# A state space scan on one core: each chunk's product of masked scores and inputs moved behind the next chunk's transposes

## The chip, the core and the metric

The kernel runs on one core of one Trainium2 chip. The metric is the device time of one execution in microseconds, lower is better. Five engines work side by side and meet only at semaphores: TensorE (PE in the profile; its weight loads are PEld), VectorE (DVE), ScalarE (ACT), GpSimd (POOL) and SyncE (SP, which here starts transfers). Each engine runs its own instructions strictly in the order in which they are written.

## The reference

The kernel computes one inference step of a hybrid decoder layer for a prompt of 1024 tokens and a sample group of 8 x 4 tokens. The change touches one mixer of it, a chunked state space scan (8 heads of 64, state size 64, chunks of 128 tokens), which is cut here to its core:

```python
acum = jnp.cumsum(dtc * A, axis=2)
seg = acum[:, :, :, None, :] - acum[:, :, None, :, :]
decay = jnp.exp(jnp.where(tril[None, None, :, :, None], seg, NEG))
cb = jnp.einsum('bcihn,bcjhn->bcijh', Cc, Bc) * decay * dtc[:, :, None]
y_diag = jnp.einsum('bcijh,bcjhp->bcihp', cb, xc)
w_end = jnp.exp(acum[:, :, -1:] - acum) * dtc
states = jnp.einsum('bcjhn,bcjh,bcjhp->bchpn', Bc, w_end, xc)
def step(h, inp):
    s_c, dec = inp
    return h * dec[:, :, None, None] + s_c, h
y_off = jnp.einsum('bcihn,bchpn,bcih->bcihp', Cc, h_in, jnp.exp(acum))
...
y = y.astype(xs.dtype) + lp['ssd_d'][:, None] * xs
y = rms_norm(y.reshape(B, T, SSD_INNER) * jax.nn.silu(z), lp['ssd_norm_g'])
```

## The kernel before

The kernel is a row of stages. Within a stage several *lanes* run beside each other, and a stage ends for all engines before the next one begins. A lane is a set of generators, one per engine; each `yield` ends a step. `together` (L128) spreads the steps of every lane evenly over a stretch of the stage that a number gives, sorts all steps by time, and so writes one fixed program for each engine. Nothing is reordered when the program runs.

The stage of the scan (`ssd`, L1399) has five lanes. The first is `Dense.lane`, 36 units of a large projection that has nothing to do with the scan: 8 matmuls of 352 columns each (L288), and one copy out of PSUM per unit, by ACT and DVE in turn (L308). It serves as filling for PE between the steps of the scan. `setup` prepares the coefficients. `front` has three steps a chunk and runs one chunk ahead of the scan: it convolves the inputs (DVE L1609 to L1615 for x, GpSimd the same lines for B and C), takes sigmoids on ACT (L1667 to L1671) and makes xs (L1689), xdt (L1694) and xw (L1695) on DVE. `scan` has five steps a chunk, for eight prompt chunks and a ninth with the sample tokens. `last` writes the states.

One chunk n of the scan goes through these lines:

- step 0: PE transposes B and C into the PSUM tile TS (L1725), which waits for the state update of chunk n - 1, since that one reads TS; ACT copies them out as bcT (L1772).
- step 1: PE makes the running sums R (L1733); DVE adds the mask (L1806); ACT takes the exponentials (L1777).
- step 2: PE makes the scores and the state's part of the output (L1743, L1752, for the sample chunk L1750); DVE multiplies the scores in (L1812, two instructions, one for each group of heads) and scales the state's part into y (L1814).
- step 3: PE makes the new state's increment (L1758); DVE updates the state (L1820, L1822).
- step 4: PE multiplies the masked scores E with xdt into the PSUM tile Y (L1766, 8 matmuls); DVE adds Y, the skip product and the gate (L1826, L1829, L1832); ACT squares and takes the root (L1782, L1784); DVE makes the normed output `yout` (L1834 to L1840).
- SP stores `yout` of chunk n in the second step of chunk n + 1 (L1852).

E, y and Y exist once; xdt, xw, skip, yout and bc exist twice, and z four times.

Of the kernel before, what the change touches and what calls it, by code (L numbers as in the profile page):

```python
# [19 lines left out]
ALU = mybir.AluOpType  # L20
ACT = mybir.ActivationFunctionType
# [10 lines left out]
TILES = [(t * P, P) for t in range(PT)] + [(SEQ, NS)]  # L32
# [8 lines left out]
SH, SP, SG, SN = 8, 64, 2, 64  # L41
SIN = SH * SP
# [8 lines left out]
EPS = 1e-6  # L51
# [1347 lines left out]
def ssd(nc, ins, outs, proj, y_b, ident, beside):  # L1399
# [3 lines left out]
    CH = PT  # L1403
    IDX = dict(dA=0, nac=8, eac=16, dt=24, wend=32, dec=40)
    NSM = 44
    with Stage(nc, "ssd") as st:
        x4 = st.sb("x4", [P, 2, SCONV, SCD])
        z = st.sb("z", [P, 4, SIN])
# [305 lines left out]

        front = Lane(3 * (CH + 1), None, front_act, front_dve, front_pool, front_sp)

        def pe_chunk(pe, n, slot, m, sample):
            pe.wait_ge(bc_made, n + 1)
            if n >= 1:
                pe.wait_ge(bc_copied, n)  # L1720
                pe.wait_ge(st_updated, n)
            else:
                pe.wait_ge(step_d, 12 + DB)
            for i in range(2):
                mm = pe.transpose(TS[:, i * P:i * P + m], bc[0:m, slot, i * P:(i + 1) * P], ident[0:m, 0:m])  # L1725
            mm.then_inc(bc_turned, 1)
            yield
            pe.wait_ge(cur_made, n + 1)
            if n >= 1:
                pe.wait_ge(seg_made, n * 2)  # L1730
            t = tri_s if sample else tri
            for h in range(SH):
                mm = pe.matmul(R[h // NH2][0:m, h % NH2, 0:m], cs(m, slot, "dA")[:, h:h + 1].broadcast_to([m, m]), t[:, :],  # L1733
                               start=True, stop=True)
                if h % NH2 == NH2 - 1:
                    mm.then_inc(r_made, 1)
            yield
            pe.wait_ge(bc_copied, n + 1)
            if n >= 1:
                pe.wait_ge(yo_read, n)  # L1740
            for g in range(SG):
                r = slice(g * SN, (g + 1) * SN)
                mm = pe.matmul(G[g][0:m, 0:m], bcT[r, 0, 0:m], bcT[r, 1, 0:m], start=True, stop=True)  # L1743
            if sample:
                pe.wait_ge(ctm_made, 2)
            for g in range(SG):
                r = slice(g * SN, (g + 1) * SN)
                if sample:
                    for b in range(DB):
                        mm = pe.matmul(G[g][0:m, 256:512], ctm[r, b, :], h0[r, b, :], start=(b == 0), stop=(b == DB - 1))  # L1750
                else:
                    mm = pe.matmul(G[g][0:m, 256:512], bcT[r, 1, 0:m], state[r, :], start=True, stop=True)  # L1752
            mm.then_inc(yo_made, 1)
            yield
            pe.wait_ge(x_made, n * 3 + 3)
            if not sample:
                for g in range(SG):
                    mm = pe.matmul(TS[g * SN:(g + 1) * SN, 256:512], bc[:, slot, g * SN:(g + 1) * SN],  # L1758
                                   xw[:, slot, g * NH2 * SP:(g + 1) * NH2 * SP], start=True, stop=True)
                mm.then_inc(st_made, 1)  # L1760
            yield
            pe.wait_ge(m_made, n * 2 + 2)
            if n >= 1:
                pe.wait_ge(y_steps, n * 3 - 2)
            for h in range(SH):
                mm = pe.matmul(Y[0:m, h * SP:(h + 1) * SP], E[0:m, h, 0:m], xdt[0:m, slot, h * SP:(h + 1) * SP], start=True, stop=True)  # L1766
            mm.then_inc(yd_made, 1)
            yield

        def act_chunk(act, n, slot, m, sample):  # L1770
            act.wait_ge(bc_turned, n + 1)
            act.copy(bcT[:, :, 0:m], TS[:, 0:2 * P].rearrange("p (i j) -> p i j", i=2)[:, :, 0:m]).then_inc(bc_copied, 1)  # L1772
            yield
            for g in range(SG):
                act.wait_ge(seg_made, n * 2 + g + 1)
                for h in range(g * NH2, (g + 1) * NH2):
                    act.activation(E[0:m, h, 0:m], E[0:m, h, 0:m], ACT.Exp, bias=cs(m, slot, "nac")[:, h:h + 1]).then_inc(exp_made, 1)  # L1777
            yield
            yield
            yield  # L1780
            act.wait_ge(y_steps, n * 3 + 3)
            act.activation(junk[0:m, :], y[0:m, :], ACT.Square, accum_out=ss[0:m, 0:1]).then_inc(squared, 1)  # L1782
            act.wait_ge(meaned, n + 1)
            act.activation(ss[0:m, 2:3], ss[0:m, 1:2], ACT.Sqrt).then_inc(rooted, 1)  # L1784
            yield

        def pool_chunk(pool, n, slot, m, sample):
# [10 lines left out]
            yield  # L1798
            yield

        def dve_chunk(dve, n, slot, m, sample):
            yield
            mask = (neg_s if sample else neg)[:, :].unsqueeze(1).broadcast_to([m, NH2, m])
            for g in range(SG):
# [16 lines left out]
                dve.wait_ge(decayed, n + 1)  # L1821
                dve.tensor_tensor(state[:, :], state[:, :], TS[:, 256:512], ALU.add).then_inc(st_updated, 1)  # L1822
            yield
            dve.wait_ge(yo_read, n + 1)
            dve.wait_ge(yd_made, n + 1)
            dve.tensor_tensor(y[0:m, :], y[0:m, :], Y[0:m, :], ALU.add).then_inc(y_steps, 1)  # L1826
            dve.wait_ge(y_steps, n * 3 + 1)
            dve.wait_ge(skip_made, n + 1)
            dve.tensor_tensor(y[0:m, :], y[0:m, :], skip[0:m, slot, :], ALU.add).then_inc(y_steps, 1)  # L1829
            dve.wait_ge(y_steps, n * 3 + 2)  # L1830
            dve.wait_ge(zs_made, n + 1)
            dve.tensor_tensor(y[0:m, :], y[0:m, :], z[0:m, n % 4, :], ALU.mult).then_inc(y_steps, 1)  # L1832
            dve.wait_ge(squared, n + 1)
            dve.tensor_scalar(ss[0:m, 1:2], ss[0:m, 0:1], 1.0 / SIN, EPS, ALU.mult, ALU.add).then_inc(meaned, 1)  # L1834
            dve.wait_ge(rooted, n + 1)
            dve.reciprocal(ss[0:m, 3:4], ss[0:m, 2:3]).then_inc(inverted, 1)
            dve.wait_ge(inverted, n + 1)
            if n >= 2:
                dve.wait_ge(stored[slot], s_count(n, slot))
            dve.scalar_tensor_tensor(yout[0:m, slot, :], y[0:m, :], ss[0:m, 3:4], gn[0:m, :], ALU.mult, ALU.mult).then_inc(normed, 1)  # L1840
            yield

        def s_count(n, slot):
            return 16 * (n // 2)
# [3 lines left out]
        def sp_program(sp):  # L1848
            def store(n):
                r0, m = TILES[n]  # L1850
                sp.wait_ge(normed, n + 1)
                sp.dma_start(y_b[r0:r0 + m, :], yout[0:m, n % 2, :]).then_inc(stored[n % 2], 16)  # L1852

            yield
            for n in range(CH + 1):
                yield
                if n >= 1:
                    store(n - 1)
                yield
                yield  # L1860
                yield
                yield
            store(CH)
            yield
            sp.wait_ge(stored[0], 16 * 5)
            sp.wait_ge(stored[1], 16 * 4)
# [2254 lines left out]
```

## Time and profile before

| | us |
|---|---|
| median of 3 executions | 3270.55 (3268.74 to 3283.62) |
| the profiled execution, whole | 3274.83 |
| its span in the trace | 3273.0 |
| PE busy in the span | 3015.6 (92%) |
| DVE busy | 1257.5 (38%) |
| ACT busy | 640.6 (20%) |

Busy shares are averages over all stages. The stage of the scan takes some 306 of the 3273 us, from about 1007 to 1313 us of the span; its eight prompt chunks lie between 1084 and 1267 us. PE's granted clock (PEclk) is given as a share of 2.4 GHz: 1.00 is that, 0.50 is 1.2 GHz, and a number between them is a mixture in that window. Matmuls of fp32 data appear in the trace as two records each, so 8 matmuls stand as x16.

### The profile page before, as it was taken

How to read it: one execution, taken by the hardware profiler on the slowest of the kernel's cores; microseconds unless marked ns; L12 is line 12 of the kernel's file. 1: busy time of each engine (PE TensorE's matmuls, PEld its weight loads, DVE VectorE, ACT ScalarE, POOL GpSimd, SP SyncE). 2: the span in 40 equal slices, each digit the busy share in tenths (PEclk: the TensorE clock that was granted, in tenths of full speed). 3: DMA queues.
4: the chain of work that ended last, by engine and by line, in shares of the span. 5: the costliest groups of instructions: out<-in, count | busy, mean ns of one | idle time of the engine just before them, and what ended most of it. 6: DMA issues, size and time to landing. Idle time of an engine off the chain costs nothing. (4 is left out here: it accounts for less than half of the span.)

```text
span 3273.0 us, 42944 instructions
## 1 busy us (share of the span) xinstructions
PE 3015.6 (92%) x15198; PEld 2004.1 (61%) x15198; DVE 1257.5 (38%) x2963; ACT 640.6 (20%) x1529; POOL 469.3 (14%) x351
## 2 busy tenths in 40 slices
PE   7999999989997899699899899899699999989998
PEld 5777777665555565454554565455488888874443
DVE  3111123225642675255555343133456656550000
ACT  2111000002220333233333221144311111110000
POOL 0001000004301432100000100011122332220000
PEclk8999999999998889899999999899799999999999
DMA  7544253428854432621110444200143333404010
GB/s 171 118 95 103 75 166 112 146 84 231 254 160 129 147 103 65 181 69 36 40 32 33 142 138 156 94 15 33 55 141 110 121 136 108 141 22 158 34 34 26
DMA packets 336639, 344.79 MB, mean 105 GB/s; under 512 B 60945, under 2 KB 305361, under 8 KB 335078
## 3 DMA queue, kind: packets, MB, share of 16 engines
q1 hardware_dynamic: 296730, 262.54, 27.6%
q10 hardware_dynamic: 39734, 79.98, 7.2%
q8 instruction: 103, 1.69, 0.2%
q14 instruction: 72, 0.59, 0.1%
HBM read 289.11 MB, written 110.01 MB: 122 GB/s over the span
## 5 line engine op out<-in xcount | busy, mean ns | idle before, releaser
L284 PE MATMUL d_ps<-d_w,mixer_u_T 128*128 128x288 f32 (+2 forms) x2048 | 610.8, 437 | 15.9 <-PEq L145 10.3
L284 PEld LDWEIGHTS d_ps<-d_w,mixer_u_T 128*128 128x128 f32 x2048 | 375.4, 195 | 150.4 <-issue 47.9
L288 PE MATMUL d_ps<-mixer_u_T,d_w 128*128 128x352 f32 x1152 | 428.9, 498 | 24.4 <-ACT d_ob L308 13.8
L2923 PE MATMUL down_ps<-down_w,feed_g_T 128*128 128x512 f32 x704 | 305.4, 596 | 8.4 <-DMA down_w<-ffn_w_down 8.4
L288 PEld LDWEIGHTS d_ps<-mixer_u_T,d_w 128*128 128x128 f32 x1152 | 206.4, 199 | 131.8 <-issue 70.1
L2923 PEld LDWEIGHTS down_ps<-down_w,feed_g_T 128*128 128x128 f32 x704 | 134.4, 191 | 177.7 <-issue 168.5
L3133 PE MATMUL ffn_ps<-up_u_T,up_up_w 128*128 128x264 f32 x704 | 165.2, 394 | 6.3 <-DMA ffn_state<-state_ffn_conv 6.3
L3133 PE MATMUL ffn_ps<-up_u_T,ffn_S 128*128 128x264 f32 x704 | 163.8, 386 | 0.0
L3133 PE MATMUL ffn_ps<-ffn_T,up_up_w 128*128 128x264 f32 x704 | 163.8, 386 | 0.0
L308 DVE COPY d_ob<-d_ps 128x288 f32<-128x288 f32 (+3 forms) x144 | 66.4, 462 | 233.0 <-PE d_ps L284 158.3
L3133 PEld LDWEIGHTS ffn_ps<-up_u_T,up_up_w 128*128 128x128 f32 x704 | 133.8, 193 | 29.5 <-issue 6.7
L3133 PEld LDWEIGHTS ffn_ps<-up_u_T,ffn_S 128*128 128x128 f32 x704 | 133.8, 190 | 22.9
L3133 PEld LDWEIGHTS ffn_ps<-ffn_T,up_up_w 128*128 128x128 f32 x704 | 133.8, 190 | 22.9
L2763 PE MATMUL mix_B<-gates_o_T,mix_wb 128*128 128x352 f32 x480 | 144.1, 464 | 0.0
L3483 PE MATMUL tail_ps_a<-feed_g_T 128*128 128x512 f32 (+1 forms) x288 | 135.9, 622 | 6.1 <-DVE tail_y_a L3513 4.2
L2763 PEld LDWEIGHTS mix_B<-gates_o_T,mix_wb 128*128 128x128 f32 x480 | 92.1, 192 | 51.5 <-issue 1.5
L1320 PE MATMUL cmp_H<-cmp_rows_T,cmp_w 128*128 128x254 f32 (+1 forms) x576 | 122.6, 373 | 0.0
L3189 DVE TENSOR_TENSOR ffn_h<-ffn_kept,ffn_ps 128x264 f32<-128x264 f32 (+2 forms) x220 | 76.3, 372 | 120.6 <-PE ffn_ps L3133 117.8
L3252 DVE SCALAR_TENSOR_TENSOR ffn_c<-ffn_h,ffn_now,ffn_c 128x1072 f32<-128x1072 f32 x88 | 117.5, 1335 | 3.1
L764 DVE CUSTOM_DVE_ANT_0 nsap_probs<-nsap_S,nsap_scaled 128x128 f32<-128x128 f32 (+11 forms) x256 | 99.7, 435 | 43.6 <-PE nsap_S L658 43.6
L708 DVE COPY nsap_probs_T<-nsap_T 128x512 f32<-128x512 f32 (+4 forms) x84 | 53.6, 639 | 162.1 <-PE nsap_T L644 159.7
L1320 PEld LDWEIGHTS cmp_H<-cmp_rows_T,cmp_w 128*128 128x128 f32 x576 | 106.9, 196 | 14.3
(467 smaller groups left out, 3783.0 us busy)
## 6 DMA issues: line engine op xcount, KB each, us to landing
out_dil_sample<-cache_dil_w ACTq DMA_DIRECT2D x10, 3264.0 KB
up_up_w<-ffn_w_up SPq DMA_DIRECT2D x44, 512.0 KB, 5.1
cmp_rows<-cache_nsa_kv SPq DMA_DIRECT2D x128, 128.0 KB
graw<-d_ob SPq DMA_DIRECT2D x72, 176.0 KB
mix_gate<-graw SPq DMA_DIRECT2D x24, 528.0 KB, 6.0
dils_qb<-proj SPq DMA_DIRECT2D x24, 512.0 KB, 6.9
d_w<-w_in SPq DMA_DIRECT2D x24, 512.0 KB, 5.4
ssd_x<-proj SPq DMA_DIRECT2D x29, 384.0 KB, 4.8
```

Of the source, the lines that this page charges most:

```text
L284: mm = pe.matmul(self.ps[u % 2][0:rows, 0:cols], self.u_T[:, k, r0:r0 + rows], self.view(i)[:, k, :], start=(k == 0), stop=(k == DK - 1))
L288: mm = pe.matmul(self.ps[u % 2][:, 0:cols], self.view(i)[:, k, x, :], self.u_T[:, k, c * third:(c + 1) * third], start=(k == 0), stop=(k = ...
L308: copy(self.ob[0:rows, u % ring, 0:cols], self.ps[u % 2][0:rows, 0:cols]).then_inc(self.copied[u % 2], 1)
L708: eng.tensor_copy(out, src).then_inc(copied[1], 1)
L764: mm = dve.tensor_tensor_reduce(probs[:, s % 3, g, p0:p0 + b - a], S[g][:, col:col + b - a], scaled[:, r % 2, g, c0:c0 + b - a], 1.0, -3.0 ...
L1320: mm = pe.matmul(H[s][:, :, 0:blocks], w1[:, s, l, :], rows_T[:, r0:r0 + (KVH - 1) * LP + 1:LP, j:j + blocks], start=(l == 0), stop=(l == ...
L2763: mm = pe.matmul(B[u % BANKS][:, 0:third], wb[:, s, k, :], o_T[:, k, c * third:(c + 1) * third], start=(k == lo), stop=(k == hi - 1))
L2923: mm = pe.matmul(ps[i % ring][:, 512 * h:512 * (h + 1)], lhs_T[:, k, r0:r0 + m], w[:, k, 512 * h:512 * (h + 1)], start=(k == 0), stop=(k = ...
L3133: mm = pe.matmul(bank(p, x)[:, 0:quarter], lhs(slot)[:, k, :], rhs(x)[:, k, :], start=(k == 0), stop=(k == KH - 1))
L3189: dve.tensor_tensor(out, a, b, ALU.add).then_inc(summed, 1)
L3252: dve.scalar_tensor_tensor(out, row[:, k:k + conv], now[:, k, a:a + 1], out, ALU.mult, ALU.add).then_inc(convolved, 1)
L3483: mm = pe.matmul(ps_a[0:m, 512 * h:512 * (h + 1)], mix_T[:, k, r0:r0 + m], w_out[:, k, 512 * h:512 * (h + 1)], start=(k == 0), stop=(k == ...
```

## The change

The Y product, the norm and the store of chunk n are taken out of the last steps of chunk n and written into chunk n + 1: the Y matmuls behind the transposes of step 0, the additions and the norm on DVE at the start of step 0, the square and root on ACT behind the copy of bcT, and the store two steps later than before. The sample chunk, the last one, keeps its own in place. No operation, tile or semaphore is added or removed.

```diff
+        def pe_diag(pe, n):
+            m, slot = TILES[n][1], n % 2
+            pe.wait_ge(m_made, n * 2 + 2)
+            if n >= 1:
+                pe.wait_ge(y_steps, n * 3 - 2)
+            for h in range(SH):
+                mm = pe.matmul(Y[0:m, h * SP:(h + 1) * SP], E[0:m, h, 0:m], xdt[0:m, slot, h * SP:(h + 1) * SP], start=True, stop=True)
+            mm.then_inc(yd_made, 1)
...
             mm.then_inc(bc_turned, 1)
+            if n >= 1:
+                pe_diag(pe, n - 1)
             yield
...
             yield
-            pe.wait_ge(m_made, n * 2 + 2)
-            if n >= 1:
-                pe.wait_ge(y_steps, n * 3 - 2)
-            for h in range(SH):
-                mm = pe.matmul(Y[0:m, h * SP:(h + 1) * SP], E[0:m, h, 0:m], xdt[0:m, slot, h * SP:(h + 1) * SP], start=True, stop=True)
-            mm.then_inc(yd_made, 1)
-            yield
+            if n == CH:
+                pe_diag(pe, n)
+            yield
...
+        def act_norm(act, n):
+            m = TILES[n][1]
+            act.wait_ge(y_steps, n * 3 + 3)
+            act.activation(junk[0:m, :], y[0:m, :], ACT.Square, accum_out=ss[0:m, 0:1]).then_inc(squared, 1)
+            act.wait_ge(meaned, n + 1)
+            act.activation(ss[0:m, 2:3], ss[0:m, 1:2], ACT.Sqrt).then_inc(rooted, 1)
...
             act.copy(bcT[:, :, 0:m], TS[:, 0:2 * P].rearrange("p (i j) -> p i j", i=2)[:, :, 0:m]).then_inc(bc_copied, 1)
+            if n >= 1:
+                act_norm(act, n - 1)
             yield
...
         def dve_chunk(dve, n, slot, m, sample):
+            if n >= 1:
+                dve_finish(dve, n - 1)
             yield
...
             for n in range(CH + 1):
                 yield
+                yield
+                yield
                 if n >= 1:
                     store(n - 1)
-                yield
-                yield
                 yield
                 yield
```

`dve_finish` holds the lines that stood in the last step of `dve_chunk` (L1824 to L1840 of before), unchanged.

What this does to the programs is seen in what each engine is given, row by row. On PE, from chunk 0's state increment (`ssd_TS<-ssd_xw,ssd_bc`) to chunk 1's scores, before; `d_ps` is the dense lane and x5 means five such instructions in a row:

```order
L1758 MATMUL ssd_TS<-ssd_xw,ssd_bc 64x256 x2
L288 MATMUL d_ps<-mixer_u_T,d_w 128x352 x5
L1766 MATMUL ssd_Y<-ssd_xdt,ssd_E 128x64 x8
L288 MATMUL d_ps<-mixer_u_T,d_w 128x352 x4
L1725 MATMUL ssd_TS<-const_ident,ssd_bc 128x128 x2
L288 MATMUL d_ps<-mixer_u_T,d_w 128x352 x4
L1733 MATMUL ssd_R<-ssd_tri,ssd_cur 128x128 x8
L288 MATMUL d_ps<-mixer_u_T,d_w 128x352 x5
L1743 MATMUL ssd_G<-ssd_bcT 128x128 x2
```

The same place now (L1734 are the transposes, L1723 the Y product, L1744 the sums R):

```order
L1769 MATMUL ssd_TS<-ssd_xw,ssd_bc 64x256 x2
L288 MATMUL d_ps<-mixer_u_T,d_w 128x352 x9
L1734 MATMUL ssd_TS<-const_ident,ssd_bc 128x128 x2
L1723 MATMUL ssd_Y<-ssd_xdt,ssd_E 128x64 x8
L288 MATMUL d_ps<-mixer_u_T,d_w 128x352 x4
L1744 MATMUL ssd_R<-ssd_tri,ssd_cur 128x128 x8
L288 MATMUL d_ps<-mixer_u_T,d_w 128x352 x5
L1754 MATMUL ssd_G<-ssd_bcT 128x128 x2
```

The Y product moved from between the two runs of dense matmuls to behind the transposes; the runs before it joined to nine. All eight prompt chunks show the same.

On DVE, chunk 2, from the state update to the next chunk's convolution, before:

```order
L1822 TENSOR_TENSOR ssd_state<-ssd_state,ssd_TS 128x256
L1826 TENSOR_TENSOR ssd_y<-ssd_y,ssd_Y 128x512
L1829 TENSOR_TENSOR ssd_y<-ssd_y,ssd_skip 128x512
L1832 TENSOR_TENSOR ssd_y<-ssd_y,ssd_z 128x512
L1834 TENSOR_SCALAR ssd_ss<-ssd_ss 128x1
L1836 RECIPROCAL ssd_ss<-ssd_ss 128x1
L1840 SCALAR_TENSOR_TENSOR ssd_yout<-ssd_y,ssd_ss,ssd_gn 128x512
L308 COPY d_ob<-d_ps 128x352
L1682 COPY ssd_cur<-ssd_small 128x44
```

And now (L1856 and L1858 are the state update, L1819 adds Y, L1833 writes the output):

```order
L1858 TENSOR_TENSOR ssd_state<-ssd_state,ssd_TS 128x256
L308 COPY d_ob<-d_ps 128x352
L1819 TENSOR_TENSOR ssd_y<-ssd_y,ssd_Y 128x512
L1822 TENSOR_TENSOR ssd_y<-ssd_y,ssd_skip 128x512
L1825 TENSOR_TENSOR ssd_y<-ssd_y,ssd_z 128x512
L1827 TENSOR_SCALAR ssd_ss<-ssd_ss 128x1
L1829 RECIPROCAL ssd_ss<-ssd_ss 128x1
L1833 SCALAR_TENSOR_TENSOR ssd_yout<-ssd_y,ssd_ss,ssd_gn 128x512
L1682 COPY ssd_cur<-ssd_small 128x44
```

Only the dense copy L308 moved, from behind the norm to ahead of the addition of Y. It does so in two of the eight chunks, 2 and 5; apart from that DVE's order is what it was.

On ACT, chunk 1 to 2, from a dense copy to the sigmoids, before (`ssd_junk,ssd_ss<-ssd_y` is the square, `ssd_bcT` the copy of the transposes):

```order
L308 COPY d_ob<-d_ps 128x352
L1782 ACTIVATE ssd_junk,ssd_ss<-ssd_y 128x512
L1784 ACT_TABLE_LOAD
L1784 ACTIVATE ssd_ss<-ssd_ss 128x1
L1772 COPY ssd_bcT<-ssd_TS 128x256
L1777 ACT_TABLE_LOAD
L1777 ACTIVATE ssd_E<-ssd_E,ssd_cur 128x128 x8
L1667 ACT_TABLE_LOAD
L1667 ACTIVATE ssd_sg<-ssd_x 128x256
```

And now (L1786 is that copy, L1780 the square, L1782 the root):

```order
L308 COPY d_ob<-d_ps 128x352
L1786 COPY ssd_bcT<-ssd_TS 128x256
L1780 ACTIVATE ssd_junk,ssd_ss<-ssd_y 128x512
L1782 ACT_TABLE_LOAD
L1782 ACTIVATE ssd_ss<-ssd_ss 128x1
L1793 ACT_TABLE_LOAD
L1793 ACTIVATE ssd_E<-ssd_E,ssd_cur 128x128 x8
L1667 ACT_TABLE_LOAD
L1667 ACTIVATE ssd_sg<-ssd_x 128x256
```

The copy of bcT moved ahead of the square and the root.

## Rows read from the trace of the kernel before

**Rows 1.** The page, part 1: busy time (share of the span) and instructions.

```profile
PE 3015.6 (92%) x15198; PEld 2004.1 (61%) x15198; DVE 1257.5 (38%) x2963; ACT 640.6 (20%) x1529; POOL 469.3 (14%) x351
```

**Rows 2.** Windows, a period each: length, busy PE, PEld, DVE, ACT, POOL, PEclk, DMA, GB/s.

```profile
1091.52:1115.17 23.65, 18.32 (x88) 12.20 (x88) 17.49 (x26) 9.63 (x20) 9.40 (x8) 0.96 0.41 139
...
1115.17:1140.31 25.14, 22.27 (x90) 15.15 (x90) 16.46 (x24) 9.39 (x19) 9.07 (x8) 0.84 0.44 136
```

**Rows 3.** Waits, 1085 to 1285 us: total us, times, longest us.

```profile
PE ssd_Y L1766 <- DVE ssd_E L1812: 15.9, 6, 5.3
...
PE ssd_TS L1725 <- DVE ssd_state L1822: 3.7, 2, 1.9
...
DVE ssd_y L1826 <- PE ssd_Y L1766: 5.9, 5, 2.1
```

**Rows 4.** Timeline, chunk 0 to 1: start, length, engine, line [idle before, releaser].

```profile
1091.52 1.27 DVE L1812 TENSOR_TENSOR ssd_E<-ssd_E,ssd_G 128x512 f32<-128x512 f32 x2
...
1092.85 2.00 PE L1766 MATMUL ssd_Y<-ssd_xdt,ssd_E 128*128 128x64 f32 x16 [1.35 <-DVE ssd_E L1812]
...
1094.13 0.42 DVE L1822 TENSOR_TENSOR ssd_state<-ssd_state,ssd_TS 128x256 f32<-128x256 f32 x1
...
1094.96 0.69 DVE L1826 TENSOR_TENSOR ssd_y<-ssd_y,ssd_Y 128x512 f32<-128x512 f32 x1
...
1100.21 0.75 DVE L1840 SCALAR_TENSOR_TENSOR ssd_yout<-ssd_y,ssd_ss,ssd_gn 128x512 f32<-128x512 f32 x1
...
1105.88 1.28 DVE L1806 TENSOR_TENSOR ssd_E<-ssd_R,ssd_neg 128x512 f32<-128x512 f32 x2
...
1106.60 2.45 ACT L1777 ACTIVATE ssd_E<-ssd_E,ssd_cur 128x128 f32<-128x128 f32 x8 [4.71 <-DVE ssd_E L1806]
...
1111.33 0.80 DVE L1689 TENSOR_TENSOR ssd_xs<-ssd_x,ssd_sg 128x512 f32<-128x512 f32 x1 [3.73 <-ACT ssd_sg L1669]
...
1115.17 1.27 DVE L1812 TENSOR_TENSOR ssd_E<-ssd_E,ssd_G 128x512 f32<-128x512 f32 x2
```

**Rows 5.** Timeline, chunk 1's Y product and the sum behind it.

```profile
1116.49 3.68 PE L1766 MATMUL ssd_Y<-ssd_xdt,ssd_E 128*128 128x64 f32 x16 [5.32 <-DVE ssd_E L1812]
...
1117.77 0.42 DVE L1822 TENSOR_TENSOR ssd_state<-ssd_state,ssd_TS 128x256 f32<-128x256 f32 x1
...
1120.28 0.69 DVE L1826 TENSOR_TENSOR ssd_y<-ssd_y,ssd_Y 128x512 f32<-128x512 f32 x1 [2.08 <-PE ssd_Y L1766]
```

**Rows 6.** Timeline, the transposes of chunk 7 behind chunk 6's state.

```profile
1240.22 0.42 DVE L1822 TENSOR_TENSOR ssd_state<-ssd_state,ssd_TS 128x256 f32<-128x256 f32 x1
...
1240.79 0.41 PE L1725 MATMUL ssd_TS<-const_ident,ssd_bc 128*128 128x128 f32 x2 [1.73 <-DVE ssd_state L1822]
...
1241.04 2.53 PE L288 MATMUL d_ps<-mixer_u_T,d_w 128*128 128x352 f32 x8
```

**Rows 7.** Windows, PE alone: length, busy time, PEclk (1.00 is 2.4 GHz).

```profile
1116.49:1120.00 3.51, 3.51 (x17) 0.50 0.99 314
...
1138.70:1141.60 2.90, 0.07 (x1) 1.00 0.93 283
...
1141.60:1143.50 1.90, 1.86 (x17) 1.00 1.02 388
```

**Rows 8.** Lines, 1040 to 1320 us: busy us, mean ns, idle before.

```profile
L308 DVE COPY d_ob<-d_ps 128x352 f32<-128x352 f32 x17 | 8.8, 518 | 22.1 <-PE d_ps L288 22.1
...
L1832 DVE TENSOR_TENSOR ssd_y<-ssd_y,ssd_z 128x512 f32<-128x512 f32 (+1 forms) x9 | 7.8, 871 | 0.3
...
L1829 DVE TENSOR_TENSOR ssd_y<-ssd_y,ssd_skip 128x512 f32<-128x512 f32 (+1 forms) x9 | 6.8, 754 | 0.3
...
L1826 DVE TENSOR_TENSOR ssd_y<-ssd_y,ssd_Y 128x512 f32<-128x512 f32 (+1 forms) x9 | 6.1, 683 | 5.9 <-PE ssd_Y L1766 5.9
```

**Rows 9.** Timeline, chunk 7's state and the sample chunk's state products.

```profile
1260.95 0.42 DVE L1822 TENSOR_TENSOR ssd_state<-ssd_state,ssd_TS 128x256 f32<-128x256 f32 x1
...
1269.39 6.26 PE L1750 MATMUL ssd_G<-ssd_h,ssd_ctm 64*32 64x256 f32 x32 [1.08 <-POOL ssd_bm L1794]
```

More of the change, by code:

```diff
@@ L1780, in act_chunk @@
             yield
[L1781 to L1784, printed above, removed]
+            if n == CH:
+                act_norm(act, n)
             yield
@@ L1799, in pool_chunk, with dve_finish @@
             yield
+        def dve_finish(dve, n):
+            m, slot = TILES[n][1], n % 2
+            dve.wait_ge(yo_read, n + 1)
+            dve.wait_ge(yd_made, n + 1)
+            dve.tensor_tensor(y[0:m, :], y[0:m, :], Y[0:m, :], ALU.add).then_inc(y_steps, 1)
+            dve.wait_ge(y_steps, n * 3 + 1)
+            dve.wait_ge(skip_made, n + 1)
+            dve.tensor_tensor(y[0:m, :], y[0:m, :], skip[0:m, slot, :], ALU.add).then_inc(y_steps, 1)
+            dve.wait_ge(y_steps, n * 3 + 2)
+            dve.wait_ge(zs_made, n + 1)
+            dve.tensor_tensor(y[0:m, :], y[0:m, :], z[0:m, n % 4, :], ALU.mult).then_inc(y_steps, 1)
+            dve.wait_ge(squared, n + 1)
+            dve.tensor_scalar(ss[0:m, 1:2], ss[0:m, 0:1], 1.0 / SIN, EPS, ALU.mult, ALU.add).then_inc(meaned, 1)
+            dve.wait_ge(rooted, n + 1)
+            dve.reciprocal(ss[0:m, 3:4], ss[0:m, 2:3]).then_inc(inverted, 1)
+            dve.wait_ge(inverted, n + 1)
+            if n >= 2:
+                dve.wait_ge(stored[slot], s_count(n, slot))
+            dve.scalar_tensor_tensor(yout[0:m, slot, :], y[0:m, :], ss[0:m, 3:4], gn[0:m, :], ALU.mult, ALU.mult).then_inc(normed, 1)
         def dve_chunk(dve, n, slot, m, sample):
+            if n >= 1:
+                dve_finish(dve, n - 1)
             yield
@@ L1823, in dve_chunk @@
             yield
[L1824 to L1840, printed above, removed]
+            if n == CH:
+                dve_finish(dve, n)
             yield
```

## The prediction, made before the changed kernel ran

> **What bounds the kernel now.** I read the page first. TensorE (PE) is busy for 92% of the span, VectorE (DVE) for 38% [rows 1]. Such a page suggests that any idle time of PE is worth its length. The change touches only the scan of the state space stage, so the next view is the stage cut at each chunk's masked product on DVE (L1812). The periods are 23.65 and 25.14 us; PE is busy 18.32 and 22.27 us of them, DVE only 17.49 and 16.46 us [rows 2]. No engine fills its period. The waits of PE in this stretch say where it stops: 15.9 us in six waits for L1812 in front of the Y matmuls, the longest 5.3 us, and 3.7 us in two waits for the state update L1822 in front of the transposes [rows 3].
>
> The timeline of one period shows what PE is waiting for, and that is what the reader should take from this part [rows 4]. It is a loop through DVE and ScalarE (ACT). L1812 starts at 1091.52; the state update ends at 1094.55; L1826, which adds Y, starts at 1094.96; the output norm (L1840) starts at 1100.21; then come the convolution of the next chunk and the mask (L1806, 1105.88), the exponentials on ACT (L1777, released by the mask after 4.71 us idle), the sigmoids on ACT (L1669), and L1689, which DVE had waited 3.73 us for. Two products of xs later, L1812 starts again, at 1115.17. DVE's idle time in it is waiting for ACT, and ACT's is waiting for DVE: each hands over to the other, so the two together are full although neither is. PE stands in the loop at one point only, the Y product. It ends just before DVE is ready for it in some chunks, and in others L1826 waits for it: 5.9 us in five waits over the nine chunks [rows 3]. PE's other work, the dense matmuls of L288, fills the gaps and has slack. The order of DVE's instructions is fixed, so whatever comes later at L1826 is later for the whole next period.
>
> **The change, part by part.** It adds and removes no instruction. Four moves matter.
>
> (1) *PE.* The Y matmuls of a chunk go behind the two transposes of the next chunk. Those transposes write TS, and wait until L1822 has read TS and updated the state. So Y no longer waits for L1812 but for L1822, which DVE runs behind L1812 and L1814. In the late chunks the trace shows what follows L1822: it ends at 1240.64, the transposes start at 1240.79, and the next matmul starts at 1241.04, thus 0.40 us from the state to the next matmul [rows 6]. In chunk 0 Y took 2.00 us, and L1826 started 2.11 us after it [rows 4]. So L1826 will start 0.40 + 2.11 = 2.5 us after the state's end when PE is at its full level.
>
> At the lower level it is more. In chunk 1 Y took 3.68 us, and L1826 started 3.79 us after Y's start [rows 5]. Adding 0.5 for the transposes (0.40, a little stretched, my estimate) gives 4.3 us. Which level holds is read from the clock of the stretches: after the stop of 5.3 us that ended at 1116.49 Y ran at 0.50, which is 1.2 GHz; after a stop of some 2.9 us, from 1138.70 on, Y ran at 1.00, which is 2.4 GHz [rows 5, 7]. How long will PE stop now? PE is busy for 18.32 us of the first period, which is nearly all at full level [rows 2]; less some 2.4 us for Y and the transposes, and with a few us more for what runs at the lower level, 16 to 19 us lie between Y and the next transposes, while DVE and ACT need about 23 us from L1826 to the next state's end (1094.96 to 1118.19, L1822 in chunk 1 starting at 1117.77 and lasting 0.42 us [rows 4, 5]). This leaves stops of about 5 us in front of the transposes of every chunk but the first, near the 5.3 us row. I take 2.5 us for chunk 0 and 4.3 us for chunks 1 to 6. Sum: 2.5 + 6 x 4.3 = 28.3 us.
>
> A rule of the Trainium skill bears on this: TensorE: Matmul & The Clock Gate, section What's actually happening, says that "the default state is throttled, and activity releases the throttle". Taken alone it would put chunk 0 at the lower level too, for 30.1 us. The rows have chunk 0 at full level, since its stop was short, and I go by them.
>
> (2) *What this replaces.* The old waits of L1826 for Y fall away inside the new ones. They are 5.9 us, of which 0.5 belongs to the sample chunk, whose Y does not move past anything: -5.4 us.  On DVE, a dense copy (L308) stands between L1822 and L1826 in two chunks, and the order now puts it there in two more; each takes 0.5 us [rows 8] and will lie inside the wait for Y: -2.0 us. DVE otherwise keeps its order exactly.
>
> (3) *GpSimd beside DVE.* L1829 and L1832 average 754 and 871 ns, where their like, L1826, takes 683 ns [rows 8]. The excess is (71 + 188) x 9 = 2.3 us. In the timeline the long ones lie beside the last operations of GpSimd's convolution. That convolution hangs on xs, not on Y, so a finish that comes 2 to 4 us later misses it: -2.3 us. If it does not, 0.
>
> (4) *The tail.* The sample chunk (the ninth) is bound by PE, so for chunk 7's Y another sum holds. Before, L1822 ended at 1261.37 and the state products L1750 started at 1269.39, behind a wait of 1.08 us for GpSimd [rows 9]: 8.0 us, of which 6.9 was PE's work. Now Y stands in that stretch: +2.0 to +3.7 us, and up to 2.1 us more when five dense matmuls run at the lower level. ACT copies bcT ahead of the norm now and not behind it, so GpSimd is done long before and its 1.1 us goes. This is 0.9 to 4.7 us more than 8.0; I take 2.5, nearer the row with a stop of 2.9 us and Y at full level, since the last period is shorter.
>
> What costs nothing: ACT's norm behind the copy of bcT (the copy can go as soon as the transposes are done, and Y comes after them anyway; the exponentials wait for the mask, as before). The stores of y_b (nine transfers on SP) stand two steps later; behind them in SP's queue are the dense stores and the loads of x. Their cover is the two steps: a period has five, so they are worth some 9 us of the 23.65, while the norm is late by 2.5 to 4.3 us only. If that cover were gone, stores of the dense lane would be late by the difference, and the dense matmuls would wait for their buffers.
>
> Sum: 28.3 - 5.4 - 2.0 - 2.3 + 2.5 = 21.1 us longer. The profiled execution took 3274.83 us (span 3273.0 and 1.8 around it), 4.3 us more than the median of the runs, 3270.55. So about 3296 us in a profile, and 3292 as the median.
>
> **The rivals.**
>
> *A. PE is the bound, as the page says: faster.* Then delaying Y lets four or five dense matmuls run in PE's stop, and the 15.9 us go: 3270.6 - 15.9 = 3254.7 us. For it: 92% busy, and PE fuller than DVE in each period. The Trainium skill, Perfetto Trace Analysis, Identifying the Most-Contended Engine, points the same way: the engine of highest occupancy is the one to improve, though for TensorE it warns against matmul busy time. Against it: in [rows 4] DVE and ACT never leave a gap that ends on PE, and the four dense matmuls only bring PE to the next wait, L1822, sooner. It decides if L1826 could start 2.5 us later without moving the next L1812, and I see nothing that would absorb it. 0.06.
>
> *B. The clock stays up: slower, but less.* All seven Y at full level: 7 x 2.5 = 17.5 instead of 28.3, and the tail 0.9: 17.5 - 5.4 - 2.0 - 2.3 + 0.9 = 8.7 us, 3279.3 us. For it: chunks 0 and 2 of before had Y at full level [rows 4, 7]. Against it: the longer stops. 0.18.
>
> *C. The wait only changes its place.* PE stops at the transposes in place of Y for about as long, and DVE has somewhere the 2 to 4 us to spare, because in late chunks L1812 stands ahead of xs and leaves small waits there. Then only the small credits and the tail remain: 3268 to 3273 us, around 3270. 0.12.
>
> *D. Every bound at its dear end:* 30.1 - 5.4 - 2.0 + 4.7, with no credit from GpSimd, = 27.4 us, 3298 us. 0.09.
>
> My own case, between B and D, has 0.55 and a range of 3284 to 3297 us.
>
> **How the numbers follow.** About 0.5% (16 us) can be told from no change here. My case ends at 3292 with most of its weight above 3287: of 0.55, some 0.47 is slower by over 0.5% and 0.08 within. D is slower. B lies within 0.5%, as does C, with 0.03 of B above. Together: slower 0.59, same 0.35, faster 0.06. The range takes in B and most of D: 3274 to 3299 us.
>
> **What the new profile would show.** Right: nearly all waits of PE before Y gone, and in their place waits of the transposes for L1822, of some 4 to 5 us in each chunk but the first; L1826's line with eight or so waits for Y of 2 to 4 us, 25 us in all; Y at 3.7 us in most chunks; periods of 26 to 27 us; L1832 near 0.69 us; the whole difference between the start and the end of this stage. Wrong: periods that stay at 24 us with L1826 waiting (C), or that shrink to PE's busy time (A); Y at 2.0 us throughout (B). What would make the prediction wrong is chiefly the clock's level at Y, worth 1.8 us in each of six chunks, and DVE and ACT having slack that one period does not show.

## The result, and the profile after

The changed kernel takes 3295.95 us (median of 5 runs, 3290.78 to 3300.35), against 3270.55 us (5 runs, 3267.73 to 3283.62). The ratio is 1.0065, with a 95% interval from 1.0052 to 1.0078: slower by some 21 us, where 21.1 were forecast. The profiled execution took 3290.78 us, 16 us more than the one of before.

The page, as it answers to [rows 1]:

```profile
span 3289.0 us, 42944 instructions
...
PE 3023.7 (92%) x15198; PEld 2011.2 (61%) x15198; DVE 1253.0 (38%) x2963; ACT 640.6 (19%) x1529; POOL 467.4 (14%) x351
```

Nothing in it tells the two kernels apart: 92% and 38%, as before. The windows of the first two periods do, cut at the masked product on DVE, which is now L1848 (against [rows 2]; columns: window, length, then busy time of PE, PEld, DVE, ACT and POOL with counts, PEclk, DMA share, GB/s):

```profile
1089.54:1114.57 25.03, 21.18 (x98) 13.72 (x97) 16.91 (x26) 9.73 (x20) 9.07 (x8) 1.00 0.39 132
1114.57:1141.85 27.28, 22.18 (x88) 14.71 (x88) 16.48 (x25) 9.38 (x19) 9.08 (x8) 0.81 0.39 120
```

The periods grew from 23.65 to 25.03 and from 25.14 to 27.28 us, while DVE's work stayed where it was. The waits over the nine chunks, 1085 to 1310 us (total, times, longest), show what they are filled with, against [rows 3]:

```profile
PE ssd_TS L1734 <- DVE ssd_state L1858: 28.0, 8, 6.2
...
DVE ssd_y L1819 <- PE ssd_Y L1723: 28.1, 9, 4.2
```

L1734 are the transposes, L1858 the state update, L1723 the Y product, L1819 the addition of Y. PE's 15.9 us in front of Y are gone. In their place stand 28.0 us in front of the transposes (3.7 before), and DVE's wait for Y has grown from 5.9 to 28.1 us. The timeline of chunks 0 and 1, against [rows 4, 5]:

```profile
1092.15 0.42 DVE L1858 TENSOR_TENSOR ssd_state<-ssd_state,ssd_TS 128x256 f32<-128x256 f32 x1
...
1092.71 0.41 PE L1734 MATMUL ssd_TS<-const_ident,ssd_bc 128*128 128x128 f32 x2 [0.83 <-DVE ssd_state L1858]
...
1092.96 1.90 PE L1723 MATMUL ssd_Y<-ssd_xdt,ssd_E 128*128 128x64 f32 x16
...
1094.96 0.69 DVE L1819 TENSOR_TENSOR ssd_y<-ssd_y,ssd_Y 128x512 f32<-128x512 f32 x1 [1.96 <-PE ssd_Y L1723]
...
1117.17 0.42 DVE L1858 TENSOR_TENSOR ssd_state<-ssd_state,ssd_TS 128x256 f32<-128x256 f32 x1
...
1117.74 0.66 PE L1734 MATMUL ssd_TS<-const_ident,ssd_bc 128*128 128x128 f32 x2 [6.19 <-DVE ssd_state L1858]
...
1118.19 3.51 PE L1723 MATMUL ssd_Y<-ssd_xdt,ssd_E 128*128 128x64 f32 x16
...
1121.81 0.69 DVE L1819 TENSOR_TENSOR ssd_y<-ssd_y,ssd_Y 128x512 f32<-128x512 f32 x1 [4.22 <-PE ssd_Y L1723]
```

State, transposes, Y and addition now form one chain. The addition starts 2.39 us after the state's end in chunk 0 (before: 0.41) and 4.22 us after it in chunk 1 (before: 2.09). The 1.8 us between the two chunks are PE's clock, which the windows of chunk 1 show, against [rows 7] (length, PE busy, PEclk, DMA share, GB/s):

```profile
1111.50:1117.70 6.20, 0.05 (x1) 0.74 0.83 271
1117.70:1121.50 3.80, 3.76 (x19) 0.50 1.13 318
```

The clock falls during the stop of 6.2 us, and Y behind it runs at 1.2 GHz. Lines over the stage, 1040 to 1340 us, against [rows 8] (busy us, mean ns, idle before):

```profile
L308 DVE COPY d_ob<-d_ps 128x352 f32<-128x352 f32 x16 | 8.3, 517 | 18.4 <-PE d_ps L288 18.4
...
L1822 DVE TENSOR_TENSOR ssd_y<-ssd_y,ssd_skip 128x512 f32<-128x512 f32 (+1 forms) x9 | 6.2, 690 | 0.3
L1825 DVE TENSOR_TENSOR ssd_y<-ssd_y,ssd_z 128x512 f32<-128x512 f32 (+1 forms) x9 | 6.2, 690 | 0.3
```

The two instructions behind the addition fell from 754 and 871 ns to 690 ns. The tail, against [rows 9]:

```profile
1276.21 0.42 DVE L1858 TENSOR_TENSOR ssd_state<-ssd_state,ssd_TS 128x256 f32<-128x256 f32 x1
...
1286.87 6.24 PE L1761 MATMUL ssd_G<-ssd_h,ssd_ctm 64*32 64x256 f32 x32
```

From the end of chunk 7's state to the state products are 10.24 us now, 8.0 before, and the wait for GpSimd is gone.

**Two measures.** The trace gives a finer measure than the whole time. The *stretch* runs from chunk 0's masked product to the start of the sample chunk's state products, and went from 177.87 us (1091.52 to 1269.39) to 197.33 us (1089.54 to 1286.87): 19.46 us longer. The stage, from its first transfer to the first of the next stage, went from 305.4 to 324.9 us, 19.5 longer, so all of it lies in the stretch. The rest of the program took 2961 to 2974 us in the ten profiles of this study, with no order among the kernels. That scatter is what blurs the whole times, so verdicts below rest on the stretch, and the ratio stands beside it. Each stretch is read from one profiled execution. Where two kernels of this study do the same work in a period, its length agrees to 0.05 us (25.03 and 25.04, 27.28 and 27.28, 20.02 and 20.02 us in chunks 0, 1 and 4 of the changed kernel and of experiment 4 below), but the clock at a single Y moves it by up to 1.8 us (27.11 and 25.29 us in chunk 6). A difference of some 2 us between two stretches is therefore not taken for an effect unless the trace shows where it lies. The kernel before had medians of 3273.81 us beside experiments 1, 2, 4 and the first form of 3, and of 3277.77 us beside the others, against 3270.55 us here; each ratio goes by its own.

### The profile page after: what moved, and what is told of

The parts are those of the page before. It is cut to its first block and busy times, and to the rows that moved or that the text cites. A ratio compares the mean times of both kernels' runs of the same rounds, so it can differ in the third digit from the quotient of the medians.

```text
span 3289.0 us, 42944 instructions
## 1 busy us (share of the span) xinstructions
PE 3023.7 (92%) x15198; PEld 2011.2 (61%) x15198; DVE 1253.0 (38%) x2963; ACT 640.6 (19%) x1529; POOL 467.4 (14%) x351
## 5 line engine op out<-in xcount | busy, mean ns | idle before, releaser
L288 PE MATMUL d_ps<-mixer_u_T,d_w 128*128 128x352 f32 x1152 | 436.3, 506 | 25.4 <-ACT d_ob L308 13.9
L308 DVE COPY d_ob<-d_ps 128x288 f32<-128x288 f32 (+3 forms) x144 | 66.4, 462 | 238.8 <-PE d_ps L284 155.8
```

Source lines behind the costliest of these rows:

```text
L288: mm = pe.matmul(self.ps[u % 2][:, 0:cols], self.view(i)[:, k, x, :], self.u_T[:, k, c * third:(c + 1) * third], start=(k == 0), stop=(k = ...
L308: copy(self.ob[0:rows, u % ring, 0:cols], self.ps[u % 2][0:rows, 0:cols]).then_inc(self.copied[u % 2], 1)
```

## The experiments

**Theory.** The pace is set by the loop through DVE and ACT, and the change puts a round trip to PE into it: state, transposes, Y, addition. Part of its length is the clock after PE's stop. **Rivals:** PE's work itself is the bound; the loss comes from what moved on DVE, ACT and SP; the clock is all of it. *Lag* is the time from the state's end to the start of the addition.

**1. Y ahead of the transposes.** All else as in the changed kernel.

```diff
         def pe_chunk(pe, n, slot, m, sample):
+            if n >= 1:
+                pe_diag(pe, n - 1)
             pe.wait_ge(bc_made, n + 1)
...
             mm.then_inc(bc_turned, 1)
-            if n >= 1:
-                pe_diag(pe, n - 1)
             yield
```

> As the changed kernel, but on TensorE the Y product of chunk n stands just ahead of the next chunk's transposes instead of behind them, so it waits for the masked product (L1848) and not for the state update. All else stays one step later. If the cost of the change is the wait for the state in front of Y inside the loop through DVE and ACT, it goes away: the addition of Y starts 0 to 0.5 us after the state's end in most chunks, and the time is 3266 to 3271 us, ratio 0.999 to 1.000 to the kernel before, some 20 to 25 us less than the changed kernel. If the cost comes from the other moves (norm on ACT behind the copy of bcT, the dense copies, the stores), it stays at 3285 to 3295 us. If PE's stops were the bound, the four or five dense matmuls that now run in them give 3255 to 3260 us.

Measured: stretch 179.6 us, median 3275.19 us, ratio 1.0008 (0.9993 to 1.0022). The median lies 4 us above what was expected, but the kernel before was 3 us slower beside it, and the ratio can't be told from 1. Waits, 1085 to 1285 us:

```profile
PE ssd_Y L1723 <- DVE ssd_E L1848: 13.2, 4, 4.5
...
DVE ssd_y L1819 <- PE ssd_Y L1723: 6.8, 7, 2.0
...
PE ssd_TS L1736 <- DVE ssd_state L1858: 5.3, 2, 3.0
```

This is the table of before with small differences [rows 3]. Swapping two matmul groups of one engine gives back 17.7 of the 19.5 us, with the norm, ACT's part and the stores all left where the change put them. What moved on DVE, ACT and SP is not the loss.

**2. Transposes that don't wait for the state.** Y stays behind the transposes, but these write into one of the tiles of the running sums, and the wait for the state goes to the scores, two steps later. The wait can't be taken off alone, since TS is read by the state update; so the tile is another one.

```diff
-                pe.wait_ge(st_updated, n)
+                pe.wait_ge(seg_made, n * 2)
...
-                mm = pe.transpose(TS[:, i * P:i * P + m], ...)
+                mm = pe.transpose(R[1][:, i, 0:m], ...)
...
             for h in range(SH):
+                if h == NH2:
+                    pe.wait_ge(bc_copied, n + 1)
...
                 pe.wait_ge(yo_read, n)
+                pe.wait_ge(st_updated, n)
...
-            act.copy(bcT[:, :, 0:m], TS[:, 0:2 * P].rearrange(...)[:, :, 0:m]).then_inc(bc_copied, 1)
+            act.copy(bcT[:, :, 0:m], R[1][:, 0:2, 0:m]).then_inc(bc_copied, 1)
```

> As the changed kernel, Y still behind the next chunk's transposes, but the transposes write the PSUM tile R[1] instead of TS, so they need not wait for the state update; PE waits for the state only where it reads it, in the step of the scores. It tells the place of Y from the wait in front of it. If the wait for the state is the cost: 3266 to 3272 us, as with Y ahead of the transposes. If it is the place of Y behind four more dense matmuls and the transposes that costs: 3285 to 3295 us.

Measured: stretch 173.9 us, median 3266.63 us, ratio 0.9978 (0.9962 to 0.9994), 4.0 us shorter than before in the stretch. Waits, 1085 to 1285 us:

```profile
PE ssd_Y L1723 <- DVE ssd_E L1851: 12.0, 4, 4.2
...
DVE ssd_y L1822 <- PE ssd_Y L1723: 5.8, 7, 2.1
```

Here PE's order of groups is that of the changed kernel. What differs is the tile of the transposes and three waits: the one for the state has gone from them to the scores, they wait for the mask instead, and half of the running sums wait until ACT has copied bcT out of the shared tile. The loss is gone. The seven periods add up to 161.8 us, against 161.7 us before and 179.0 us in the changed kernel; the 4.0 us below the kernel before lie in the tail, since the sample chunk's transposes don't wait either (3.5 us from chunk 7's state to the state products, 8.0 before). So it is the wait for the state in front of Y that costs, not Y's place in the step.

**3. Fill the stop.** Extra matmuls ahead of the transposes keep PE at work; they write scratch values into Y, which the real product overwrites, so no part of the computation is left out. The first run had five of them in every chunk.

```diff
         def pe_chunk(pe, n, slot, m, sample):
+            if n >= 1:
+                if n >= 2:
+                    pe.wait_ge(y_steps, (n - 1) * 3 - 2)
+                for _ in range(5):
+                    pe.matmul(Y[:, :], tri[:, :], h_raw[:, 0:2, :, :].rearrange("p b q n -> p (b q n)"), start=True, stop=True)
```

> As the changed kernel, with five extra matmuls of 512 columns (about 4.3 us of PE, their result is overwritten by Y) in front of the transposes of chunks 1 to 8. They fill the stop of PE. If the loop through DVE and ACT is the bound and the lower clock at Y is a part of the cost, they are free and give back 1.7 us in each of five or six chunks: Y at 2.0 us, clock at 1.00, time 8 to 11 us below the changed kernel, 3281 to 3286 us. If the clock at Y does not matter: no change, about 3292 us. If PE is the bound: 30 us and more on top, 3320 us.

Measured: stretch 194.2 us, median 3287.64 us, ratio 1.0043 (1.0025 to 1.0061). The fill took 4.46 us. In chunks 0, 3 and 6 it was not done when the state was, and there it was late itself: lags 5.66, 4.00 and 4.76 us. Where it was done in time or nearly so, in chunks 1, 2, 4 and 5, the lags were 2.98, 2.40, 2.57 and 2.46 instead of 4.2, 4.2, 4.2 and 3.2. The run can't price the clock, since it mixes both.

The second had four matmuls, behind chunks 1 to 5 only (`if 2 <= n <= 6`).

> The filling matmuls again, but four (3.4 us) and only in chunks 2 to 6, where PE's stop in front of the transposes is over 4 us; in the first trial they were longer than the stop of some chunks. If the clock at Y is 1.7 us a chunk of the cost: Y at 1.9 to 2.0 us in these chunks, the addition of Y 2.4 to 2.6 us after the state's end instead of 3.2 to 4.2, and the stretch from chunk 0's masked product to the sample chunk's state products 188 to 191 us instead of the 197.3 us of the changed kernel; time 3283 to 3288 us. If only the state wait counts, not the clock: 196 to 198 us, as the changed kernel.

Measured: stretch 190.6 us, 6.8 less than the changed kernel, as expected; median 3294.56 us, ratio 1.0053 (1.0034 to 1.0073). The median missed the expected 3283 to 3288 us: the kernel before was 7 us slower beside it than in the result, and the interval of the ratio overlaps that of the changed kernel, so the whole times don't confirm the gain. It is read from the one profile, whose rest of the program was 10 us longer. Lags of chunks 0 to 6: 2.40, 3.94, 2.40, 2.40, 2.94, 2.39, 3.07. Chunks 1 and 2:

```profile
1128.46 0.41 PE L1739 MATMUL ssd_TS<-const_ident,ssd_bc 128*128 128x128 f32 x2 [2.76 <-DVE ssd_state L1863]
...
1128.71 3.44 PE L1723 MATMUL ssd_Y<-ssd_xdt,ssd_E 128*128 128x64 f32 x16
...
1155.47 0.41 PE L1739 MATMUL ssd_TS<-const_ident,ssd_bc 128*128 128x128 f32 x2 [1.27 <-DVE ssd_state L1863]
...
1155.72 1.90 PE L1723 MATMUL ssd_Y<-ssd_xdt,ssd_E 128*128 128x64 f32 x16
```

Where 1.27 us of the stop remained, Y took 1.90 us and the lag was 2.40; where 2.76 us remained, it still took 3.44. PE was given 3.6 us of work more in each of five chunks and the stretch became shorter. So PE's work is not the bound. And the clock is a part, 6.8 us here, but not all: 12.7 us stay with Y at 1.90 us in four of the seven chunks. With a lag of 2.40 us in all seven the lags would add up to 16.8 us, against 26.4 in the changed kernel; by this estimate the clock is 9.6 us of the 19.5, and some 10 us would stay without it.

**4. PE's move alone.** The kernel before, with only PE's program changed.

```diff
             mm.then_inc(bc_turned, 1)
+            if n >= 1:
+                pe_diag(pe, n - 1)
             yield
...
-            pe.wait_ge(m_made, n * 2 + 2)
...
-            mm.then_inc(yd_made, 1)
+            if n == CH:
+                pe_diag(pe, n)
```

> The kernel before with the PE part of the change alone: Y behind the next chunk's transposes; DVE, ACT and the stores stand where they stood. If Y's place behind the state wait is the whole cost: as the changed kernel or 1 to 3 us more (two dense copies stand behind the norm again, and bcT of the sample chunk is copied behind the norm again), 3291 to 3296 us. If the moves on DVE and ACT carry the cost: near the kernel before, 3270 us.

Measured: stretch 198.5 us, median 3290.96 us, ratio 1.0051 (1.0031 to 1.0070). Waits, 1085 to 1305 us:

```profile
PE ssd_TS L1734 <- DVE ssd_state L1829: 28.9, 8, 6.2
...
DVE ssd_y L1833 <- PE ssd_Y L1723: 27.9, 8, 4.2
...
POOL ssd_ctm L1799 <- ACT ssd_bcT L1779: 10.2, 1, 10.2
```

The eight matmuls of each Y, moved by themselves, bring the whole loss: 28.9 and 27.9 us, as in the changed kernel. With the other moves on top the stretch is 1.2 us shorter (197.3), which is a sum of three things. The tail is 2.1 us shorter; the last line shows why: in the sample chunk the copy of bcT stands behind the norm here, and GpSimd waits for it. The two dense copies take 0.9 us less, since they lie inside the wait for Y. Against this, chunk 6's Y takes 3.51 us in the changed kernel and 1.90 us here, behind the same stop of 1.73 us, and its lag is 1.8 us longer.

**5. All but PE's move.** The changed kernel, with Y back in step 4 (`pe_diag(pe, n)` there for every chunk, none behind the transposes).

> The changed kernel with the Y product put back to its old place on PE; the norm on ACT stays behind the copy of the next bcT, the dense copies and the stores stay moved. My forecast called the ACT move free because Y comes behind the transposes anyway. Alone it should not be free: the square must wait for transposes that stand four dense matmuls behind Y. By the times of before that is 0.3, 3.0, 1.8, 3.3 and 3.7 us in chunks 0 to 4 and nothing later; less 1 us for the dense copies and 1 us for the sample chunk: 10 us over the kernel before, 3280 us, stretch 187 us. If these moves are free by themselves: 176 us, 3270 us.

Measured: stretch 189.8 us, median 3289.16 us, ratio 1.0035 (1.0020 to 1.0049), 12.0 us longer than before in the stretch, where 10 were expected. The wait of ACT for the transposes in front of the copy of bcT, in chunk 1:

```profile
1119.91 0.37 ACT L1783 COPY ssd_bcT<-ssd_TS 128x256 f32<-128x256 f32 x1 [12.79 <-PE ssd_TS L1734]
```

and DVE's waits for the square, 1085 to 1275 us:

```profile
DVE ssd_ss L1824 <- ACT ssd_junk L1777: 13.5, 8, 3.6
```

PE comes to the transposes only behind its dense matmuls. ACT sits idle in front of the copy until then, the square stands behind it, and DVE, which has made its additions, waits for the square. The kernel before has eight waits of 0.79 us there, 6.3 us. So ACT's norm behind the copy of bcT costs 7.2 us by itself, in chunks 1, 3 and 4. Most of the other 4.8 us are a cost that was not expected. The change moved a dense copy (L308) ahead of the addition of Y in chunk 2, and here the dense matmuls which that copy waits for stand behind Y:

```profile
DVE d_ob L308 <- PE d_ps L288: 4.5, 1, 4.5
```

DVE waits 4.5 us for them, the lag of chunk 2 is 4.9 us where it was 0.4 before, and the square of that chunk is no longer late. In the changed kernel neither order costs this: DVE's waits for the square are 0.79 us in each chunk and it does not wait for that dense copy, since Y comes behind both the dense matmuls and the transposes. The costs don't add: PE's move hides the other two.

**6 and 7. A shorter loop.** If the loop is what counts, then what should help is taking ACT's round trip out of it. In the changed kernel DVE waits for ACT's square and root in every chunk (0.79 and 1.36 us in chunk 1). Experiments 1 and 2 were run again with `dve_finish` split: the mean goes behind the first instruction of the next convolution, and the reciprocal and `yout` to the start of step 1, ahead of the mask.

```diff
+        def dve_mean(dve, n):
+            m = TILES[n][1]
+            dve.wait_ge(squared, n + 1)
+            dve.tensor_scalar(ss[0:m, 1:2], ss[0:m, 0:1], 1.0 / SIN, EPS, ALU.mult, ALU.add).then_inc(meaned, 1)
...
             eng.tensor_tensor(x, x, cw[0:m, :, c0:c1], ALU.mult).then_inc(sem, 1)
+            if c0 == 0 and n >= 2:
+                dve_mean(eng, n - 2)
...
             yield
+            if n >= 1:
+                dve_norm(dve, n - 1)
             mask = (neg_s if sample else neg)[:, :].unsqueeze(1).broadcast_to([m, NH2, m])
```

> Y ahead of the transposes as in the first experiment, and on DVE the norm cut in three: the additions at their place, the mean behind the first operation of the next convolution, root and output behind the convolution. DVE then no longer waits 0.8 + 1.4 us a chunk for ACT's square and root. If the loop through DVE and ACT sets the pace, each of seven periods is 2 us shorter: stretch 164 to 168 us instead of 179.6, time 12 to 15 us below the kernel before, 3257 to 3260 us. If PE's work is the pace by then, the gain is smaller, 3263 us.

> The transposes in R[1] as in the second experiment, with the norm cut in three. If the loop sets the pace: stretch 159 to 163 us instead of 173.9, time 3251 to 3256 us. PE's own work in the stretch, about 18.5 us a chunk, puts the floor near 157 us.

Measured: stretches 159.4 and 158.2 us, medians 3256.89 and 3254.28 us; ratios 0.9938 (0.9923 to 0.9953) and 0.9927 (0.9910 to 0.9944). Both beat the kernel before, by some 20 and 24 us, and both stretches are shorter than was expected. DVE's timeline of the second, chunk 2:

```profile
1136.80 1.27 DVE L1863 TENSOR_TENSOR ssd_E<-ssd_E,ssd_G 128x512 f32<-128x512 f32 x2
...
1143.52 0.18 DVE L1689 COPY ssd_cur<-ssd_small 128x44 f32<-128x44 f32 x1
...
1145.81 0.15 DVE L1609 TENSOR_SCALAR ssd_ss<-ssd_ss 128x1 f32<-128x1 f32 x1
...
1148.52 0.15 DVE L1842 RECIPROCAL ssd_ss<-ssd_ss 128x1 f32<-128x1 f32 x1
...
1155.16 0.80 DVE L1696 TENSOR_TENSOR ssd_xs<-ssd_x,ssd_sg 128x512 f32<-128x512 f32 x1 [4.50 <-ACT ssd_sg L1676]
...
1159.01 1.27 DVE L1863 TENSOR_TENSOR ssd_E<-ssd_E,ssd_G 128x512 f32<-128x512 f32 x2
```

Neither the mean (L1609) nor the reciprocal (L1842) is preceded by an idle time any more, and the period is 22.2 us. Of DVE's waits for ACT one large one is left, 4.5 us for the sigmoid. The step from experiment 1 to its split form is 20.2 us, from experiment 2 to its own 15.7 us. Waits of 2.15 us a chunk over seven chunks are 15.1 us of each. In the first form the lags are also 2.8 us shorter together, with Y at the full level in more chunks, and the part behind chunk 7's masked product 1.7 us; 0.7 us stay unexplained. In the second the lags give 1.4 us more and that part takes 1.8 us back.

## Where the prediction was right, and where not

The total and the mechanism came as forecast. Some of its steps missed in size, and one came true without the reason that was given for it. The steps one by one, in the stretch:

| step | forecast, us | measured, us |
|---|---|---|
| (1) lags behind the state, chunks 0 to 6 | 28.3 | 26.4 |
| (2) old waits for Y and the two dense copies that stood in the lags | -5.4 - 1.0 | -6.1 |
| (2) the two dense copies moved into them | -1.0 | -0.9 |
| (3) GpSimd beside DVE | -2.3 | -2.2 |
| (4) tail | +2.5 | +2.2 |
| sum | +21.1 | +19.4 |

The measured sum meets the 19.46 us of the stretch.

*(1)* The lags were 2.39, 4.22, 4.22, 3.92, 4.23, 3.20 and 4.21 us; 2.5 and six times 4.3 were forecast. The level of the clock was forecast for each chunk, and chunk 5 missed. Its Y began at the full level and ended at the lower one (columns: window, length, PE busy, PEclk, DMA share, GB/s):

```profile
1226.00:1229.00 3.00, 2.98 (x19) 0.69 0.55 125
...
1226.00:1227.50 1.50, 1.48 (x13) 0.89 0.22 69
1227.50:1229.00 1.50, 1.50 (x8) 0.50 0.89 180
```

That took 1.1 us off the 4.3. Experiments 1, 2 and 4 show that this chain is the cause and that it alone is enough; 3 shows that the clock is a part of it.

*Length of the stops.* About 5 us were forecast in front of all transposes but the first. They were 0.83, 6.19, 4.69, 4.18, 4.39, 4.02, 1.73 and 1.94 us. The last two miss, for two reasons. In front of chunk 6's Y PE had already stopped for 1.64 us shortly before, waiting for a dense copy, so less of the stop was left for the transposes. In front of chunk 7's Y there were only 24.6 us from one pair of transposes to the next, where the five before had 26.1 to 27.3. Chunk 6's Y ran at the lower level all the same, and so its 4.3 us came true, but not by a stop of about 5 us. That was luck: in experiment 4 the same stop of 1.73 us was followed by a Y at full level, and the term would have been 1.9 us too large.

The quoted rule of the Trainium skill, TensorE: Matmul & The Clock Gate, section What's actually happening, was weighed for chunk 0. By it alone that Y would have run at the lower level; the trace has it at 1.90 us and PEclk 1.00, behind a stop of 0.83 us, as the rows of before had it. For chunks 1 to 4, with stops of 4.18 to 6.19 us and Y at 3.42 to 3.52 us, the trace agrees with it.

*(2)* The old lags were 0.41, 2.09, 0.40, 2.08, 1.25, -0.08 and -0.08 us, together 6.1; they hold the waits for Y, 5.4 us, and in chunks 0 and 3 a dense copy. The other two, in chunks 2 and 5, came to stand inside the wait for Y, as the order of DVE's instructions had it.

*(3), (4)* held to 0.1 and 0.3 us. For (3) the other runs agree: the two instructions behind the addition took 12.4 to 12.9 us over nine chunks in the four kernels whose addition comes late (the changed one, both forms of 3, and 4), and 14.5 to 16.4 us in the six others. That GpSimd is the reason rests on its working at those moments; no run took it away.

*What costs nothing.* The stores cost nothing that the trace shows: in experiment 1 they and the norm stand as in the change, and the stretch is within 1.7 us of before. ACT's norm behind the copy of bcT costs nothing as long as Y comes behind the transposes, which is the reason that the prediction gave; in experiment 1, with Y just ahead of them, DVE's waits for the square are 0.79 us too. Experiment 5, with dense matmuls between Y and the transposes, prices it at 7.2 us. The dense copy ahead of the addition hangs on Y's place as well, which the prediction did not say: with Y ahead of the dense matmuls it costs 4.5 us.

*The rivals.* A, PE as the bound: experiment 3 gave PE 18 us more work and the stretch fell. The Trainium skill, Perfetto Trace Analysis, section Identifying the Most-Contended Engine, points at the engine of highest occupancy, but warns that matmul busy time is not a good measure for TensorE. This case's trace agrees with the warning: PE was busy for 92% of the span, and 18 us more work for it went with a stretch 6.8 us shorter. B, the clock stays up: it did so throughout for one Y in seven; its 8.7 us lie under the 19.5 measured, and experiment 3 shows in four chunks how it would have looked. C, the wait only changes place: PE's stops did change place, but DVE had no time to spare behind them. The lags grew by 20.3 us and the seven periods by 17.3 us, and the moved dense copies and GpSimd account for the difference. D needed a tail of 4.7 us and no credit from GpSimd; they were 2.2 us and 2.2 us.

The whole time, 3295.95 us, lies 4 us above the forecast 3292, the profiled execution, 3290.78 us, lies 5 us below the forecast 3296, and the ratio gives +21 us. These are inside the 13 us by which the rest of the program differs between profiles.

## What to carry to other kernels

Where two engines hand work to each other in a loop, neither is full and neither looks like the bound; look for the loop by following one period of the timeline, and ask of every move whether it puts another engine's round trip into it. Moving a matmul group on an engine that runs in order moves it behind all waits of the groups in front, so read what those wait for before counting what the moved group itself gains. The cheap gain is the other way round: put work that is not in the loop between a request to another engine and the use of its answer.

## What was not expected of the hardware

The length of a stop alone did not tell at which level the matmuls behind it run. Before, a stop of 2.9 us was followed by a Y at 1.00 [rows 7]. In experiment 3, with four matmuls, a stop of 2.8 us behind 7.7 us of unbroken work at full level was followed by a Y at 0.54 (columns: window, length, PE busy, PEclk, DMA share, GB/s):

```profile
1118.00:1122.10 4.10, 4.10 (x15) 1.00 0.31 110
1122.10:1125.70 3.60, 3.60 (x9) 1.00 0.68 205
1125.70:1128.50 2.80, 0.04 (x2) 1.00 1.03 375
1128.50:1132.20 3.70, 3.70 (x19) 0.54 1.14 313
```

In the changed kernel's chunk 6 a stop of only 1.73 us, which followed one of 1.64 us and 0.86 us of dense matmuls between them, led to 3.51 us for Y:

```profile
1249.57 0.86 PE L288 MATMUL d_ps<-mixer_u_T,d_w 128*128 128x352 f32 x2 [1.64 <-DVE d_ob L308]
...
1252.16 0.66 PE L1734 MATMUL ssd_TS<-const_ident,ssd_bc 128*128 128x128 f32 x2 [1.73 <-DVE ssd_state L1858]
...
1252.62 3.51 PE L1723 MATMUL ssd_Y<-ssd_xdt,ssd_E 128*128 128x64 f32 x16
```

In the same place of experiment 4 a stop of the same 1.73 us led to 1.90 us for Y:

```profile
1260.56 0.41 PE L1734 MATMUL ssd_TS<-const_ident,ssd_bc 128*128 128x128 f32 x2 [1.73 <-DVE ssd_state L1829]
...
1260.81 1.90 PE L1723 MATMUL ssd_Y<-ssd_xdt,ssd_E 128*128 128x64 f32 x16
```

And in experiment 3, with four matmuls, a stop of 2.76 us led to 3.44 us (chunk 1), one of 2.77 us to 2.44 us (chunk 4). The fall of the clock need not come within the stop, either. In chunk 5 of the changed kernel PEclk was 1.00 during the whole stop of 4.02 us and fell about 1.1 us after PE had started again, in the middle of Y. The Ys of 2.46 us (chunk 7 of the changed kernel), 2.48 us (chunk 1 of experiment 3 with five matmuls) and 2.44 us (chunk 4 with four) began and ended in the same way. What sets the moment of the fall was not tried and stays open.
